# Moving the x1 rows, one weight load and the overflow index work at the start of the expert stage

### What is the reference?

```python
mix = jnp.concatenate([attn, conv], axis=-1) @ w_out[l]
x = _layer_norm(DEEPNORM_ALPHA * x + gate1 * mix, ln1_g[l], ln1_b[l])      # x1
h2 = (x * (1.0 + scale2) + shift2).reshape(bsz * seq, d)
...                                    # router: group top-1, then expert top-2
for g in range(N_GROUPS):
    hid = jax.nn.silu(jnp.einsum('td,edf->tef', h, w_gate[g])) \
        * jnp.einsum('td,edf->tef', h, w_up[g])
    y = y + jnp.einsum('tef,te,efd->td', hid, combine[:, g], w_down[g])
x = _layer_norm(DEEPNORM_ALPHA * x + gate2 * moe, ln2_g[l], ln2_b[l])
```

### What was edited?

x1 of block 0 moves from VectorE to GpSimd, with block 1's behind the statistics of block 2; the stores of blocks 2 and 3 move from SyncE's queue to ScalarE's, behind the copies of the first transposed rows; the store of block 1 moves behind ScalarE's loop over blocks. The load of down weights 5 waits for the first gather too. Eight small index operations move ahead of the first expert's product, and two matmuls whose result is not used, ahead of the first expert, go away. The other lines adapt semaphore counts.

```diff
--- before.py
+++ after.py
@@ -486,10 +486,8 @@
             load_gu(5)
             for n in range(2):
                 sp.wait_ge(st_h2[n], 32)
+            sp.wait_ge(gathered[0], 16)
             load_dn(5)
-            for n, i in enumerate(X1_BY_DVE):
-                sp.wait_ge(x1_last, 2 + len(X1_BY_DVE) + n + 1)
-                sp.dma_start(x1_dram.rearrange("(i p) n -> i p n", p=P)[i], xs[:, i]).then_inc(st_x1[i], 16)
             for i in (2, 3):
                 sp.wait_ge(st_x1[i], 16)
             load_gu_part(GU_RING - 1, 1)
@@ -603,7 +601,7 @@
                 pool.wait_ge(scaled, 2)
                 pool.wait_ge(normed, i + 1)
                 g.tensor_tensor(xs[:, i], xs[:, i], g1r[:], ALU.mult).then_inc(pool_did, 1)
-                pool.wait_ge(pool_did, 1)
+                pool.wait_ge(pool_did, i + 1)
                 g.tensor_tensor(xs[:, i], xs[:, i], b1r[:], ALU.add).then_inc(x1_done, 1)
 
 
@@ -627,9 +625,10 @@
                 g.tensor_tensor(shift_n[:, n:n + 1], neg_mean[:, n:n + 1], rstd[:, n:n + 1], ALU.mult).then_inc(shift_done, 1)
 
             inv_std_shift(0)
+            x1_rows(0)
             inv_std_shift(1)
+            inv_std_shift(2)
             x1_rows(1)
-            inv_std_shift(2)
             inv_std_shift(3)
             pool.wait_ge(mixg_done, NOUT)
             g.memset(xg[0][:], 0.0).then_inc(xg_clear, 1)
@@ -638,8 +637,8 @@
                 pool.wait_ge(st_h2[n], 32)
             pool.wait_ge(xg_clear, 1)
             gather(0, xg[0], gathered[0])
-            pool.wait_ge(x1_done, 1)
-            pool.wait_ge(x1_last, 2 + len(X1_BY_DVE))
+            pool.wait_ge(x1_done, 2)
+            pool.wait_ge(x1_last, len(X1_BY_DVE))
             g.memset(xg[1][:], 0.0).then_inc(xg_clear, 1)
             pool.wait_ge(xg_clear, 2)
             gather(1, xg[1], gathered[1])
@@ -679,7 +678,7 @@
             pool.wait_ge(divided, 1)
             g.tensor_tensor(x1_back[:, 1], x1_back[:, 1], g2r[:], ALU.mult).then_inc(pool_did, 1)
             inv_std(TC + 3)
-            pool.wait_ge(pool_did, 2)
+            pool.wait_ge(pool_did, 3)
             g.tensor_tensor(x1_back[:, 1], x1_back[:, 1], bb2r[:], ALU.add).then_inc(fin_done[1], 1)
             inv_std(TC)
 
@@ -794,15 +793,14 @@
                 store_h2(i)
                 normal(i)
                 if i == 1:
-                    act.wait_ge(x1_last, 2)
+                    act.wait_ge(x1_done, 1)
                     store_x1(0)
                 act.wait_ge(h2t_done, i + 1)
                 if i == 1:
                     act.wait_ge(logit_done, 1)
                 s.copy(h2T_of(i).rearrange("p k t -> p (k t)"), flat[:, 0:D]).then_inc(h2t_ev, 1)
-                if i == 1:
-                    act.wait_ge(x1_done, 1)
-                    store_x1(1)
+            act.wait_ge(x1_done, 2)
+            store_x1(1)
             row_out(6)
             act.wait_ge(h2_done, TC + 1)
             store_h2(TC - 1)
@@ -817,7 +815,7 @@
             act.wait_ge(gap_done, 2)
             s.activation(sc[:, 2, 0], sc[:, 1, 0], ACT.Exp).then_inc(gap_exp, 1)
             row_out(7)
-            act.wait_ge(x1_last, 2 + 2 * len(X1_BY_DVE))
+            act.wait_ge(x1_last, 2 * len(X1_BY_DVE))
 
             def xe_copy(j):
 
@@ -863,6 +861,8 @@
             s.copy(x_first[:, 0:KC // 2].rearrange("p k t -> p (k t)"), flat[:, 0:512]).then_inc(xe_half_ev, 1)
             act.wait_ge(xe_done, 1)
             s.copy(x_first[:, KC // 2:].rearrange("p k t -> p (k t)"), flat[:, 512:D]).then_inc(xe_ev, 1)
+            for i in X1_BY_DVE:
+                store_x1(i)
             for j in range(NPAIR):
                 pair(j)
             hid_t(NE - 1, 1)
@@ -1061,12 +1061,6 @@
                     w.scalar_tensor_tensor(out=split(h2p[i % 2])[:, :, ks], in0=split(h2nat)[:, :, ks],
                                            scalar=rstd[:, i:i + 1], in1=split(b2r)[:, :, ks],
                                            op0=ALU.mult, op1=ALU.add).then_inc(h2_done, 1)
-                if i == 1:
-                    dve.wait_ge(normed, 1)
-                    dve.wait_ge(scaled, 2)
-                    w.tensor_tensor(xs[:, 0], xs[:, 0], g1r[:], ALU.mult).then_inc(x1_last, 1)
-                    dve.wait_ge(x1_last, 1)
-                    w.tensor_tensor(xs[:, 0], xs[:, 0], b1r[:], ALU.add).then_inc(x1_last, 1)
 
 
             def choose(first, n):
@@ -1159,7 +1153,7 @@
             for i in X1_BY_DVE:
                 w.tensor_tensor(xs[:, i], xs[:, i], g1r[:], ALU.mult).then_inc(x1_last, 1)
             for n, i in enumerate(X1_BY_DVE):
-                dve.wait_ge(x1_last, 2 + n + 1)
+                dve.wait_ge(x1_last, n + 1)
                 w.tensor_tensor(xs[:, i], xs[:, i], b1r[:], ALU.add).then_inc(x1_last, 1)
 
 
@@ -1196,16 +1190,17 @@
             link(w.tensor_scalar(tmp, pos, 1.0 / SLOTS, None, ALU.mult))
             blocks_beyond(kc8(over), kc8(tmp), 8, ALU.is_ge)
 
+            link(w.scalar_tensor_tensor(out=colo, in0=blk0, scalar=-1.0, in1=over, op0=ALU.add, op1=ALU.add))
+            link(w.tensor_scalar(q2, colo, float(NOVP), None, ALU.is_ge))
+            link(w.scalar_tensor_tensor(out=colo, in0=q2, scalar=-float(NOVP), in1=colo, op0=ALU.mult, op1=ALU.add))
+            link(w.tensor_tensor(tmp, q2, over, ALU.subtract))
+            link(w.scalar_tensor_tensor(out=rowv, in0=tmp, scalar=float(SLOTS), in1=pos, op0=ALU.mult, op1=ALU.add))
+            link(w.tensor_scalar(beyond, pos, float(SLOTS), None, ALU.is_ge))
+            link(w.tensor_scalar(tmp, beyond, -1.0, -float(NOWHERE), ALU.add, ALU.mult))
+            link(w.tensor_tensor(rowv, rowv, tmp, ALU.add))
+
             def overflow_hot():
 
-                link(w.scalar_tensor_tensor(out=colo, in0=blk0, scalar=-1.0, in1=over, op0=ALU.add, op1=ALU.add))
-                link(w.tensor_scalar(q2, colo, float(NOVP), None, ALU.is_ge))
-                link(w.scalar_tensor_tensor(out=colo, in0=q2, scalar=-float(NOVP), in1=colo, op0=ALU.mult, op1=ALU.add))
-                link(w.tensor_tensor(tmp, q2, over, ALU.subtract))
-                link(w.scalar_tensor_tensor(out=rowv, in0=tmp, scalar=float(SLOTS), in1=pos, op0=ALU.mult, op1=ALU.add))
-                link(w.tensor_scalar(beyond, pos, float(SLOTS), None, ALU.is_ge))
-                link(w.tensor_scalar(tmp, beyond, -1.0, -float(NOWHERE), ALU.add, ALU.mult))
-                link(w.tensor_tensor(rowv, rowv, tmp, ALU.add))
                 column_hot(colhot_ov, colo, NOVP)
                 settle()
                 row_hot(rowv).then_inc(hot_done, 1)
@@ -1586,9 +1581,6 @@
                                    colhot[:, c, :, half * HALF:(half + 1) * HALF], start=c == 0, stop=c == 7)
             ins.then_inc(tab_done, 1)
             spread_row(7)
-            pe.wait_ge(row_ev, 7)
-            for n in range(2):
-                t.matmul(ps[:, ROW_BANK[6]], ones[:], gate2r[:, 0:512], start=True, stop=True)
 
             def expert_rows(j, sem_done, sem_half=None):
                 for k in range(KC):
```

### What does the profiler show before the change?

One profiled execution on the slowest core, in us unless ns is written; L12 is line 12 of the kernel. 1 busy time (PEld: TensorE's weight loads), 2 busy tenths in 40 slices (PEclk: granted clock), 3 DMA queues, 4 the chain that ended last, 5 costly groups with the idle time before them and its releaser, 6 DMA issues.

```text
span 556.5 us, 6468 instructions
## 1 busy us (share of the span) xinstructions
PE 513.5 (92%) x2514; PEld 276.1 (50%) x2514; DVE 285.4 (51%) x519; ACT 103.9 (19%) x171; POOL 100.8 (18%) x111
## 2 busy tenths in 40 slices
PE   3999999999999999999986999999998898999883
PEld 2455468644445454444673555555554454555431
DVE  4774998755855583255988422222222222133377
ACT  1000210323142403000241211111120111311020
POOL 2000000143124220041522111112110111111005
PEclk9999999999999999999996899999998998989988
DMA  9999679943640283089999899999999999999943
GB/s 262 359 362 351 227 241 313 305 168 134 227 152 8 69 258 131 2 358 417 414 376 360 333 388 421 415 415 418 414 417 418 413 417 415 417 417 412 356 185 151
DMA packets 71856, 171.31 MB, mean 308 GB/s; under 512 B 7966, under 2 KB 45906, under 8 KB 63632
## 3 DMA queue, kind: packets, MB, share of 16 engines
q1 hardware_dynamic: 64880, 154.32, 73.4%
q10 hardware_dynamic: 2480, 8.44, 3.9%
q0 software_dynamic: 4464, 8.12, 3.9%
HBM read 160.65 MB, written 18.35 MB: 322 GB/s over the span
## 4 chain that ended last, share of the span: by engine, by line
PE 61%; DMA 13%; DVE 12%; SPq 9%; issue 3%; ACT 1%; POOL 0%; DVEq 0%; POOLq 0%
PE ps L1606 17%; PE ps L1477 11%; PE ps L1523 10%; PE ps L1615 8%; DVE acc_rows L924 5%; SPq L402 4%; DMA w_gu<-in_w_up_dram 4%; PE ps L1597 3%; PE ps L1447 3%; DMA ada_stage<-in_w_ada_dram 2%; SPq L448 2%; DMA w_stage<-in_w_in_dram 2%; DMA y_tok<-y_dram 2%; PE ps L1466 2%; DMA y_dram<-ysb,slot_row 1%
## 5 line engine op out<-in xcount | busy, mean ns | idle before, releaser
L1606 PE MATMUL ps<-w_gu,xT 128*64 128x256 f32 x1024 | 122.2, 393 | 3.7 <-DMA w_gu<-in_w_up_dram 3.4
L1606 PEld LDWEIGHTS ps<-w_gu,xT 128*64 128x64 f32 x1024 | 73.6, 141 | 42.5 <-issue 5.1
L1477 PE MATMUL ps<-hT,w_stage 128*128 128x512 f32 x192 | 84.8, 595 | 0.0
L1244 DVE TENSOR_TENSOR ysb<-ps,rows_gate 64x512 f32<-64x512 f32 x64 | 44.1, 689 | 63.2 <-PE ps L1615 62.7
L1615 PE MATMUL ps<-w_dn,hidT 128*64 128x512 f32 x256 | 63.1, 614 | 5.4 <-issue 4.7
L1235 DVE TENSOR_TENSOR hid<-ps,silu_sb 128x128 f32<-128x128 f32 x32 | 9.3, 291 | 94.4 <-ACT silu_sb L838 94.4
L924 DVE SCALAR_TENSOR_TENSOR acc_rows<-ada_stage,csil,acc_rows 128x256 f32<-128x256 f32 x112 | 55.3, 493 | 4.0
L1477 PEld LDWEIGHTS ps<-hT,w_stage 128*128 128x128 f32 x192 | 35.5, 190 | 41.0 <-issue 41.0
L1523 PE MATMUL ps<-wo,mixT 128*128 128x512 f32 (+1 forms) x144 | 55.6, 545 | 0.0
L1388 PE MATMUL ps<-hT,w_first 128*128 128x512 f32 x96 | 44.7, 611 | 0.9 <-DVE hT L950 0.9
L619 POOL DMA_INDIRECT y_dram<-ysb,slot_row x15 | 15.2, 1011 | 146.9 <-DVE ysb L1244 146.9
(11 more groups left out here) (212 smaller groups left out, 494.4 us busy)
## 6 DMA issues: line engine op xcount, KB each, us to landing
w_gu<-in_w_gate_dram SPq DMA_DIRECT2D x32, 1024.0 KB, 19.8
w_gu<-in_w_up_dram SPq DMA_DIRECT2D x32, 1024.0 KB, 23.6
w_dn<-in_w_down_dram SPq DMA_DIRECT2D x32, 1024.0 KB, 24.1
ada_stage<-in_w_ada_dram SPq DMA_DIRECT2D x16, 1024.0 KB, 7.3
w_stage<-in_w_in_dram SPq DMA_DIRECT2D x9, 1024.0 KB, 8.2
ada_in<-in_w_ada_dram SPq DMA_DIRECT2D x12, 512.0 KB, 9.5
y_dram<-zeros ACTq DMA_DIRECT2D x4, 1024.0 KB, 5.8
wo<-in_w_out_dram SPq DMA_DIRECT2D x2, 2048.0 KB, 11.2
```

Of the source, the lines that this page charges most:

```text
L1244: ins = w.tensor_tensor(to[e * HD:(e + 1) * HD, b * 512:(b + 1) * 512], ps[b * HD:(b + 1) * HD, 6 + e, :], gate2r[b * HD:(b + 1) * HD, b * ...
L1477: ins = t.matmul(ps[:, 6], st[:, k, (f % 2) * P:(f % 2 + 1) * P], hT[:, k], start=k == 0, stop=k == KC - 1)
L1606: ins = t.matmul(ps[a * SLOTS:(a + 1) * SLOTS, 2 + e, 0:2 * P], rows_in[:, k, e * SLOTS:(e + 1) * SLOTS], weights[:, :, k, a * P:(a + 1) * ...
```

### How long did it take before?

| | before |
|---|---|
| median of 3 runs | 557.96 us (555.15 to 558.31) |
| the profiled execution's own time / its span | 558.31 / 556.5 us |
| busy share PE, DVE, ACT, POOL | 92%, 51%, 19%, 18% |
| chain that ended last | PE 61%, DMA 13%, DVE 12%, SPq 9% |
| DMA over the span | 171.31 MB, mean 308 GB/s |
| first expert gather issued / first gate matmul | 297.04 / 304.80 us |

### Faster or slower?

The edit cost 0.90% of the run time.

| | before | after |
|---|---|---|
| median | 556.69 us (5 runs) | 561.41 us (560.93 to 562.82, 5 runs) |
| ratio, 95% interval | | 1.0090 [1.0068, 1.0111] |
| the profiled execution's own time / span | 558.31 / 556.5 us | 560.08 / 558.3 us |
| first gather issued / first gate matmul | 297.04 / 304.80 us | 299.71 / 305.83 us |
| weights of expert 8 begin to be issued | 310.54 us | 312.81 us |

The kernel became 0.9% slower, about 4.7 us by the medians. The profiled execution of before is the slowest of its five runs (558.31), so the two spans differ by 1.8 us only.

What follows compares the result with a forecast made beforehand. DMA, not TensorE, was taken as the bound from about 314 us to the end of weight loads. 3.5 us gained, about 2.5 given back and half a microsecond of routing mostly hidden gave 556.8 us, range 552.5 to 560.5.

Steps and rivals of the forecast that it cites:

- the expert stage is bound by DMA, and only idle ahead of the saturated stream counts: From about 314 us to the end of weight loads: DMA-bound; the end moves only by DMA idle before the stream saturates.
- the first gather, alone, would take some 3 us and TensorE would start 2 to 3 us earlier, closing most of a 3.5 us gap: Start of the first expert: gather 5.81 to some 3 us without down weights 5 beside it; 3.5 us gained in the sum.
- the moved row block delays the routing by perhaps 1 us, mostly hidden: Block 1's rows beside the last block's chain, before routing: perhaps 1 us later; half a microsecond, mostly hidden, in the sum.
- the sum: Whole kernel: 3.5 us gained, about 2.5 given back, half a microsecond for routing mostly hidden; 0.5 to 1.5 us less.
- the late stores of x1 blocks 2 and 3 fall into the old gap: Stores behind ScalarE's copies, around the first gather: claimed to fall into the "former gap", with no cost of their own.
- the old gap: DMA's idle from 302 to 314 us before the change, 3.5 us lost, while the next load waits for the first expert's matmuls.
- the store of block 1 comes some 5 us later and leaves about 1 us idle near 281 us: Before the experts: the late store of x1 row block 1 delays the gate weights behind it; DMA idles about 1 us.
- the removed matmuls and the moved index operations cost nothing: Around the first expert: removing the warm-up matmuls, and moving eight index operations from where the first silu was awaited, costs nothing.
- The way to slower that the prediction named: Routing slips 2 us, late x1 stores hold back expert 8's weights another 3: 563 us; slower by over 1% given 0.08.

### Why was the prediction wrong?

It forecast 556.8 us, no change within 1%, with a small gain; measured were 561.41 us against 556.69, a loss of 0.9%. The loss has two causes of about equal size. One is the x1 rows moved on GpSimd: put back alone, the kernel took 558.68 us, 2.7 us less. The other is the load of expert 5's down weights and the stores of x1 blocks 2 and 3, both held back: put back alone, it took 559.23 us, 2.2 us less. With both put back the kernel took 555.84 us, ratio to before 0.9994 [0.9976, 1.0013].

- *That the expert stage is bound by DMA, and only idle ahead of the saturated stream counts*: right. DMA idles 4.2 us more between 278 and 317 us, and the last expert weights that the chain waits for land 3.5 us later (506.05 against 502.53).
- *That the first gather, alone, would take some 3 us and TensorE would start 2 to 3 us earlier, closing most of a 3.5 us gap*: wrong, the first step that failed. The gather took 4.2 us instead of 5.8 (no run shows 3 us, the shortest took 4.1), and it was issued 2.7 us later than before, so the first gate matmul came 1.0 us later. With the x1 rows put back the gather was early again and the first gate matmul came 1.4 us ahead of before, but the kernel was still 2.1 us slower: the load ahead of expert 8's weights, which are the first to reuse a ring buffer, waited for the late x1 stores, so these weights went out at 310.43 us, as late as before (310.54). The gap was not the first expert's alone in before either: SyncE stood 3.0 us at the stores of x1 blocks 2 and 3 before it issued the load at 305.31 us. And holding the down weights did little for the gather: with that wait taken away it took 4.5 us.
- *That the moved row block delays the routing by perhaps 1 us, mostly hidden*: the mechanism was right, the size was not; this and the next step are where the sum went wrong. VectorE beside GpSimd cost 1.4 us (with one operation at 2.02 us instead of 0.42, h2 of the last block was begun at 286.90 instead of 285.47), and it went on: TensorE idled, its granted clock fell to 0.50, and the router matmuls took 3.64 us instead of 1.98. Nor was it hidden: the slot list, the gather and the first expert all wait for the router. With block 0 alone put back on VectorE the long operations stay and the kernel takes 560.44 us, so most of this part belongs to block 1's later place; a cost of block 0 of up to 1 us is within the intervals.
- *That the late stores of x1 blocks 2 and 3 fall into the old gap*, priced at nothing: wrong. They were issued 6.4 us later, behind the gather and two copies, and SyncE, which issues in order, stood at their landing for 6.8 us. The up half of ring buffer 7, the 1.0 MB of weights that reuses the memory of these blocks, went out at 312.43 instead of 305.31 us, right in front of expert 8's weights (312.81 instead of 310.54). Before, the old gap had held this megabyte; after, it delays the full stream, by an estimate at 416 GB/s by up to 2.5 us. The stores and the held load together cost the 2.2 us above.
- *That the store of block 1 comes some 5 us later and leaves about 1 us idle near 281 us*: the delay was right (282.59 against 277.52 us), the idle was larger: 1.9 us at 278 to 285 us instead of 0.2, and 1.0 at 290 to 293 us instead of 0.2: the gate half of buffer 7, which waits for this store, was issued at 290.92 instead of 283.51 us.
- *That the removed matmuls and the moved index operations cost nothing*: right; what is left with both causes undone equals before.

The way to slower that the prediction named, the routing 2 us late and the late stores holding back expert 8 by 3, for 563 us, is close to what happened: the gather was 2.7 us late and expert 8's weights 2.3. A time over 1% slower was given a chance of 0.08. The sum counted the closing of the old gap as gain and let the late stores fall into the same gap.

The Trainium skill, "SBUF — State Buffer", section "Who interferes with whom", says that a VectorE instruction with two SBUF inputs contends with a GpSimd instruction that reads SBUF, and one with at most one SBUF input, outside the two-port modes, does not. The trace agrees: beside the same GpSimd addition the operation on `xs` and `h2nat` took 2.02 us and ended at 282.84, 0.3 us after that addition (282.55), while the multiplication just before it, with one input in PSUM, took its usual 0.42 us.

What stays open: how each cause divides. For the first, block 1's x1 rows and its store came back together, so the late routing and the gate half that waited for the store were not told apart; with the rows back, DMA's idle at 278 to 285 and 290 to 293 us fell from 2.9 to 0.5 us. For the second, with the wait of down weights 5 taken away alone the kernel took 560.23 us, 1.2 us less with overlapping intervals; the stores alone were not put back in a run. And three matmuls that kept TensorE busy through its idle brought the router matmuls back to 1.98 us, but took 2.82 us themselves; the time was 561.03 us, not told apart from the change as it stands, so the clock's share isn't shown.

### What carries over to other kernels?

Where a stage ends bound by an in-order load queue, ask of each moved operation when the first load of the saturated stretch is issued and what stands in front of it: a load that uses idle time is free, and the same load behind a later wait can cost up to its whole transfer (here 1.0 MB, 2.5 us by an estimate at 416 GB/s). Moving an operation off a busy engine is no gain if it then runs beside that engine's two-input operations on the chain that feeds the next stage. A wait added for one transfer must be priced together with everything queued behind it: here the first expert began 1.4 us ahead of before once the rows were put back, and the kernel was still 2.1 us slower.

### What did the runs show of the hardware?

VectorE's operation with two SBUF inputs was not slowed in proportion: 0.42 became 2.02 us and 1.28 became 3.45 us, after the change and with block 0 put back alike. Both ended within 0.2 us of where they would have if they had begun when GpSimd's operation ended (282.55 and 279.25 us) and taken their usual time. And an idle of 1.35 us on TensorE, followed by short transposes, cost more than itself: the granted clock was 0.90 in the 5 us from 285 and 0.50 in the 3 us after, and sixteen router matmuls took 3.64 us instead of 1.98; with three filler matmuls in the idle they took 1.98 us, at a granted clock of 1.00.
